# Stick-breaking attention: minus absolute value, exponential and logarithm for both heads of a pair in one instruction each, and both heads' weights ahead of the next exponential

**Trace summary.** How to read it: one execution, slowest core, us unless ns; L and a number is a source line. 1 busy time by engine, 2 the same in 40 slices (tenths; PEclk the granted TensorE clock), 3 DMA queues, 4 the chain that set the end, 5 groups by cost and what they waited for, 6 DMA issues and landing times.

```text
span 656.5 us, 9977 instructions
## 1 busy us (share of the span) xinstructions
PE 647.1 (99%) x3574; PEld 539.6 (82%) x3574; DVE 460.2 (70%) x627; ACT 384.4 (59%) x561; POOL 163.6 (25%) x123
## 2 busy tenths in 40 slices
PE   9999999999999999999999999999999999999996
PEld 6888887577888888888887888777888888888885
DVE  6498766877697878786457646676678788886532
ACT  7556355866757667666345435665567676767330
POOL 0323300001053434441001000680123434343000
PEclk9999999999999999999999999999999999999999
DMA  9887633004356363637652663304255444544601
GB/s 351 335 302 282 226 129 129 1 6 189 132 199 245 136 247 128 246 138 283 231 192 73 250 249 135 129 1 189 100 182 202 180 204 165 219 147 182 247 1 64
DMA packets 18971, 115.60 MB, mean 176 GB/s; under 512 B 2911, under 2 KB 3453, under 8 KB 6013
## 3 DMA queue, kind: packets, MB, share of 16 engines
q1 hardware_dynamic: 17789, 111.52, 45.4%
q10 hardware_dynamic: 1152, 3.67, 1.6%
HBM read 114.14 MB, written 1.05 MB: 175 GB/s over the span
## 4 chain that ended last, share of the span: by engine, by line
PE 93%; ACT 2%; DVE 2%; issue 1%; POOL 1%; DVEq 0%; POOLq 0%; ACTq 0%
PE ps L1422 27%; PE ps L1429 14%; PE ps L1379 11%; PE ps L1380 11%; PE ps L1381 11%; PE ps L1451 5%; PE ps L1506 2%; PE ps L1750 1%; PE ps L1634 1%; PE ps L1370 1%; PE ps L1678 1%; PE ps L1900 1%; PE ps L1884 1%; PE ps L1600 1%; POOL sb_splo L1351 1%
## 5 line engine op out<-in xcount | busy, mean ns | idle before, releaser
L777 DVE TENSOR_TENSOR wlo<-raw,whi 128x2048 fp32r<-128x2048 f32 x99 | 226.9, 2323 | 72.8 <-ACT whi L413 72.7
L413 ACT CAST whi<-raw 128x2048 fp32r<-128x2048 f32 x99 | 185.8, 1917 | 48.8 <-PE ps L1381 42.0
L1422 PE MATMUL ps<-xpair,whi 128*128 128x512 f32 x768 | 183.3, 391 | 0.0
L1422 PEld LDWEIGHTS ps<-xpair,whi 128*128 128x128 f32 x768 | 141.2, 188 | 27.6
L1429 PEld LDWEIGHTS ps<-xpair,wlo 128*128 128x128 f32 x768 | 98.5, 191 | 3.7
L1429 PE MATMUL ps<-xpair,wlo 128*128 128x256 f32 x768 | 99.6, 283 | 0.0
L1327 POOL TENSOR_TENSOR hidf<-act_g,conv 128x512 f32<-128x512 f32 x22 | 76.0, 3455 | 85.1 <-ACT act_g L671 85.1
L1379 PE MATMUL ps<-whi,hid_hi 128*128 128x512 f32 x176 | 68.5, 389 | 0.0
L1380 PE MATMUL ps<-wlo,hid_hi 128*128 128x512 f32 x176 | 68.5, 389 | 0.0
L1381 PE MATMUL ps<-whi,hid_lo 128*128 128x512 f32 x176 | 68.5, 389 | 0.0
L1379 PE MATMUL ps<-whi,xpair 128*128 128x512 f32 x168 | 67.7, 403 | 0.1
(11 more groups left out here) (197 smaller groups left out, 789.0 us busy)
## 6 DMA issues: line engine op xcount, KB each, us to landing
raw<-in_weights SPq DMA_DIRECT2D x101, 1024.0 KB, 4.9
c_gpost<-in_gpost ACTq DMA_DIRECT2D x4, 512.0 KB, 5.7
raw<-in_weights SPq DMA_DIRECT2D x3, 512.0 KB, 6.6
c_gpre<-in_gpre ACTq DMA_DIRECT2D x3, 512.0 KB, 4.3
h<-in_x SPq DMA_DIRECT2D x2, 512.0 KB, 3.9
out<-h SPq DMA_DIRECT2D x4, 256.0 KB, 2.0
raw<-in_weights SPq DMA_DIRECT2D x2, 256.0 KB, 4.7
t<-in_masks SPq DMA_DIRECT2D x1, 512.0 KB, 12.0
```

The costliest lines, as they stand in the source:

```text
L413: act.copy(whi[:, slot, :], raw[:, slot, :]).then_inc(hi_done, 1)
L777: dve.tensor_tensor(wlo[:, slot, :], raw[:, slot, :], whi[:, slot, :].bitcast(F32), ALU.subtract).then_inc(lo_done, 1)
L1422: pe.matmul(ps[:, b0 + m, :], whi[:, slot, cols], xpair[:, kt].rearrange("p a c -> p (a c)"), start=kt == 0, stop=kt == KT - 1, skip_group ...
```

**Timings so far.**

| what | value |
|---|---|
| median of 3 executions | 658.02 us (657.94 to 658.09) |
| the profiled execution: time, span | 658.28 us, 656.5 us |
| busy over the span | PE 99%, DVE 70%, ACT 59%, POOL 25% |
| granted TensorE clock | 1.00 of full speed in the stretches read |
| L1203 minus absolute value, 128x384, 16 times | median 548 ns, first 409.5, last 436.7 us |
| L713 exponential, 128x384, 16 times | median 524 ns, first 410.0, last 437.5 us |
| L717 logarithm, 128x384, 16 times | median 520 ns, first 410.9, last 438.4 us |
| L1210 softplus, 128x384, 16 times | median 548 ns, first 411.5, last 439.0 us |
| L1349 high part, 16 times | median 503 ns, first 412.1, last 440.7 us |
| L1351 low part, 16 times | median 1008 ns, longest 2928 ns, first 412.7, last 441.2 us |

**Reference program.**

```python
z = jnp.einsum('bthd,bshd->bhts', qt, k).astype(jnp.float32) * scale
strict = s_idx[None, :] < t[:, None]
log_beta = jax.nn.log_sigmoid(z)
log_1mb = jnp.where(strict, log_beta - z, 0.0)
after = lax.cumsum(log_1mb, axis=3, reverse=True) - log_1mb
a = jnp.where(strict, jnp.exp(log_beta + after), 0.0)
o = jnp.einsum('bhts,bshd->bthd', a.astype(v.dtype), v)
```

**Patch.** In each pair, minus absolute value, exponential and logarithm become one instruction over both heads (768 columns in two banks or one tile) in place of two. ScalarE's order in the loop goes from weights(n,0), exponential(n+2,0), weights(n,1), exponential(n+2,1), logarithms to weights(n,0), weights(n,1), exponential(n+2), logarithm(n+2). VectorE's order goes from softplus(n+1,0), minus absolute(n+2,0), softplus(n+1,1), minus absolute(n+2,1) to both softpluses and then minus absolute(n+2). Softplus, the split into parts, sums, weights and values stay one per head.

```diff
-            def sb_exp(n, hd):
-
-                act.wait_ge(sb_absd, 2 * n + hd + 1)
-                act.activation(sb_sp[:, n % 3, hd], sb_sp[:, n % 3, hd], ACT.Exp).then_inc(sb_exp1, 1)
-
-            def sb_log(n, hd):
-                act.wait_ge(sb_exp1, 2 * n + hd + 1)
-                act.activation(sb_sp[:, n % 3, hd], sb_sp[:, n % 3, hd], ACT.Ln, bias=1.0).then_inc(sb_ln, 1)
+            def sb_exp(n):
+
+                act.wait_ge(sb_absd, n + 1)
+                act.activation(sb_sp[:, n % 3], sb_sp[:, n % 3], ACT.Exp).then_inc(sb_exp1, 1)
+
+            def sb_log(n):
+                act.wait_ge(sb_exp1, n + 1)
+                act.activation(sb_sp[:, n % 3], sb_sp[:, n % 3], ACT.Ln, bias=1.0).then_inc(sb_ln, 1)
...
                 for hd in range(2):
                     sb_weights(n, hd)
-                    if n + 2 < NP:
-                        sb_exp(n + 2, hd)
+                if n + 2 < NP:
+                    sb_exp(n + 2)
                 if n == 0:
                     act.wait_ge(unit_used, ODD_END["unit", 5])
                     act.copy(vbuf[:, :, BLK:2 * BLK], ps[:, 6:8, :]).then_inc(in_free_act, 1)
                 if n + 2 < NP:
-                    for hd in range(2):
-                        sb_log(n + 2, hd)
+                    sb_log(n + 2)
...
-            def sb_minus_abs(n, hd):
-
-                z = ps[:, sb_bank(n) + hd, 0:384].bitcast(U32)
+            def sb_minus_abs(n):
+
+                z = ps[:, sb_bank(n):sb_bank(n) + 2, 0:384].bitcast(U32)
                 dve.wait_ge(sb_z, n + 1)
                 if n >= 3:
-                    dve.wait_ge(sb_spl, 2 * (n - 3) + hd + 1)
-                dve.tensor_scalar(sb_sp[:, n % 3, hd].bitcast(U32), z, 0x80000000, None,
+                    dve.wait_ge(sb_spl, 2 * (n - 3) + 2)
+                dve.tensor_scalar(sb_sp[:, n % 3].bitcast(U32), z, 0x80000000, None,
                                   ALU.bitwise_or).then_inc(sb_absd, 1)
...
                     if step == ("unit", 5, 0):
-                        for hd in range(2):
-                            sb_minus_abs(0, hd)
+                        sb_minus_abs(0)
                         for hd in range(2):
                             sb_softplus(0, hd)
-                        for hd in range(2):
-                            sb_minus_abs(1, hd)
+                        sb_minus_abs(1)
...
                 for hd in range(2):
                     if 1 <= n and n + 1 < NP:
                         sb_softplus(n + 1, hd)
-                    if n + 2 < NP:
-                        sb_minus_abs(n + 2, hd)
+                if n + 2 < NP:
+                    sb_minus_abs(n + 2)
```

More of the change, by code:

```diff
@@ L733, in _ @@
                         act.preload_act_table_set("natural_log_exp_and_others")
-                        for hd in range(2):
-                            sb_exp(0, hd)
-                        for hd in range(2):
-                            sb_log(0, hd)
+                        sb_exp(0)
+                        sb_log(0)
                     if step[2] == 1:
@@ L740, in _ @@
                         if c == 5:
-                            for hd in range(2):
-                                sb_exp(1, hd)
-                            for hd in range(2):
-                                sb_log(1, hd)
+                            sb_exp(1)
+                            sb_log(1)
                         if c < 5:
@@ L1208, in sb_softplus @@
                 sp = sb_sp[:, n % 3, hd]
-                dve.wait_ge(sb_ln, 2 * n + hd + 1)
+                dve.wait_ge(sb_ln, n + 1)
                 dve.scalar_tensor_tensor(sp, ps[:, sb_bank(n) + hd, 0:384], 0.0, sp, ALU.max,
```

**Outcome.** The edit hardly moved the run time (+0.41%).

The changed kernel takes 660.86 us (median of 6, 660.47 to 661.19) against 658.15 us (median of 6) before: 2.71 us more, ratio 1.0041, 95% interval 1.0031 to 1.0051. The profiled execution took 660.85 us with a span of 659.0 us; before it was 658.28 and 656.5.

The account below looks back on a forecast made before the run. It took a loop through VectorE and ScalarE as the bound, 3.30 us a step growing to 3.67. Loss: 1.85 + 0.35 + 0.8 - 0.95, about 2.1, rounded up to 2.2 us, giving 660.2 us, range 658.7 to 661.5.

Parts of the forecast that it names:

- The new loop takes 3.67 us: Pair loop, changed kernel: two softpluses 0.95, minus absolute value 0.95, exponential 0.81, logarithm 0.81, handovers about 0.15; 0.37 us longer.
- It is this loop that limits, not the order of the instructions: Pair loop, changed kernel: the merged softplus, minus absolute value, exponential, logarithm loop sets the pace, at 3.67 us a step.
- The loop costs 1.85 us over five steps: Pair 2 to pair 7: each of five steps 0.37 us longer than the 3.30 us before, 1.85 us in all.
- Filling the pipeline costs 0.8 us at pair 0 and 0.35 at pair 2: Pipeline start: about 0.35 us lost in pair 2, and 0.8 us taken for pair 0, partly hidden or not by GpSimd's subtraction.
- The end has 0.95 us of slack: Last pair: GpSimd's last subtraction ends at 442.26, TensorE takes it at 443.21; this 0.95 us offsets the loss.
- In the kernel before, a loop through VectorE and ScalarE set the pace: Pair loop before the change: VectorE and ScalarE set the pace, 3.30 us between head 0's softpluses, with TensorE nearly full.
- the rival way to a faster kernel at 656.9 us: If TensorE's wait for head 1's weights sets the pace, 0.3 us over four or five pairs returns; faster by over 0.2%: 0.08.
- A merged instruction saves 0.2 us on ScalarE and 0.15 on VectorE: Merged 768-element instructions: about 0.81 us on ScalarE and 0.95 on VectorE, 0.2 and 0.15 us less than two of 384.

**Why the prediction was right, and where it missed.**

It forecast 660.2 us, in a range from 658.7 to 661.5, with 0.70 for slower. The kernel took 660.86 us instead of 658.15 (the runs with parts of the change stand beside a 658.31 us of the kernel before, and their differences are against that). The main cause of the measured outcome: in the merged form softplus, minus absolute value, exponential and logarithm of following pairs make a chain with no overlap inside a pair, and this loop of 3.67 us now sets the pace of pairs 2 to 7, where a step took 3.20 us on average before. With pairs 2 to 7 alone changed (merged and in the new order) the kernel took 659.93 us, 1.62 over before. Merging pairs 0 and 1 alone cost 0.83 us, and the two add (1.71 and 0.86 us in the traces, 2.54 for the whole change).

- **The new loop takes 3.67 us.** Right, and it was exactly that in all five steps: 0.93 for two softpluses' starts, then 0.99, 0.87 and 0.88. The cost of a 768-element ScalarE instruction was put at 0.81 us and measured 0.845; the handovers, put at 0.15 in all, were some 0.10, and the two softpluses 0.93 and not 0.95. These errors cancel, so that the sum is right to the hundredth is luck; that this loop limits is not. The slope that the trace now gives, (845 - 524) / 384 = 0.84 ns an element, agrees with the 0.833 ns that the Trainium skill states in "ScalarE: Activation LUTs", "Step-by-step: what each stage is for".
- **It is this loop that limits, not the order of the instructions.** Right. With the new order but nothing merged the kernel took 657.48 us, 0.83 less than before. With the merged minus absolute value moved between the two softpluses, so that one softplus leaves the loop, the kernel took 659.62 us, 1.31 over before and not 2.71; in the traces 1.21 us came back. How much of the longer loop is the longer instructions, and how much that each waits for both heads, no run separates.
- **The loop costs 1.85 us over five steps.** Too small: the mis-sized term. The forecast took 3.30 us for each step of the kernel before, from one step in the middle. The five steps before were 2.95, 3.16 and three times 3.30, 16.01 us together, so 18.37 is 2.36 more, half a microsecond over the estimate. This is all of what the forecast's sum was short by, 2.05 us against 2.55 in the traces; rounding that sum up to 2.2 hid a part of it.
- **Filling the pipeline costs 0.8 us at pair 0 and 0.35 at pair 2.** Near: 0.85 and 0.24 measured, together 1.09 at pair 2's softplus (423.58 against 422.49).
- **The end has 0.95 us of slack.** Right: GpSimd's last result used to lie ready for 0.95 us before TensorE came, and now for 0.06, so 0.89 was used up. With measured terms the sum is 2.36 + 1.09 - 0.89 = 2.56, against 2.55 at the last sums and 2.5 in the span.
- **In the kernel before, a loop through VectorE and ScalarE set the pace.** Wrong, though it did not enter the sum. The chain of waits before ran from the scores over the sums to head 0's weights, past an exponential to head 1's weights and back to the scores, 3.30 us a pair. That is the loop that the weights-first order shortens, and it was named only as the rival way to a faster kernel at 656.9 us: its condition held, its result did not. With that order alone the kernel gained 0.83 us (0.68 in the traces). It was no more, since a third loop, two pairs long and through GpSimd, needs 6.4 us for two pairs, 3.2 each, and takes over; the gain lay ahead of pair 2's softplus (0.32 us) and behind pair 7's (0.31 us), and between them almost nothing (15.96 us against 16.01). In the merged form both are hidden behind the 3.67.
- **A merged instruction saves 0.2 us on ScalarE and 0.15 on VectorE.** Too much by a factor of two or more. Two exponentials back to back take 0.93 us, not 2 x 0.52, and two minus absolute values 1.02, not 2 x 0.55, as their records overlap; merged they take 0.845 and 0.95, so 0.08 and 0.07 are saved. For ScalarE this agrees with "ScalarE: Activation LUTs", "What ACT_TABLE_LOAD costs", of the Trainium skill, which has back-to-back activations overlap by some 93 ns; here it is 2 x 0.52 - 0.93 = 0.11 us. So the change had some 0.2 us of engine time a pair to give, on two engines that were not full (ScalarE busy 4.43 and VectorE 5.00 of 6.00 us in the middle of the loop before), and lengthened the step by 0.47 us for it.

**What to carry to other kernels.**

Before merging two small instructions of a pipeline, add up the loop of waits that they stand in, from one turn's instruction to the same one of the next turn: merging saves only the part of an instruction's fixed cost that two neighbours do not already overlap (0.07 to 0.08 us here), while each consumer in the loop now waits for both halves and not for the first (a loop that could do 2.95 us became one of 3.67). Reordering and merging are separate changes; here one gained 0.7 us in the traces, the other cost 3.2, and together they looked like a plain loss. And measure the step of the kernel before over the whole loop, not in its steady middle, as its first steps can be shorter (here 2.95 and 3.16 us against 3.30).

**What the runs showed of the hardware.**

VectorE's weight split (two SBUF inputs, 2048 elements) holds GpSimd up in a cast as in a subtraction: in the kernel after, a cast that takes 0.50 us took 2.57, started at 414.36 beside a split that ran from 414.00 to 416.58, and ended 0.35 us behind it; with one instruction for each head it was the subtraction that got caught, 1.0 us stretched to 2.93. The split itself took 2.58 us there and 2.29 alone, having started 0.42 us before GpSimd's subtraction ended. GpSimd's side of this agrees with the Trainium skill, "SBUF — State Buffer", "SBUF: two separate sides", by which the port pair of the two engines is an exclusive lock for a whole instruction and the other one blocks. VectorE's 0.29 us are less than the 0.42 us of its overlap with GpSimd. VectorE's softplus and minus absolute value, which read PSUM, did not hold GpSimd up: its cast and subtraction stayed at 0.50 and 1.01 us beside them in the whole loop.
